# Order of work at the feed-forward entry: token copies, two sums and the final norm moved in a two-block transformer kernel

## The diff under test

The eight token copies come ahead of the root on ScalarE, in all four feed-forwards; they had stood behind it, four on each side of a weight split. VectorE forms T1 and T3 before it takes the reciprocal, T1 after four copies and T3 after eight; T2 and T4 stay behind the first two gate evictions. In ffn0 the final root's reciprocal and the eight final gains leave the gate and up pairs and stand among the evictions of the first group's down products, one gain ahead of each.

```diff
@@ formed_sums_dve
-        dve.wait_ge(S("formed_base"), KT * f + KT)
         for name in names:
             p0, p1, after = sums[name]
+            dve.wait_ge(S("formed_base"), KT * f + (QT if name == "T1" else KT))
             if name in ("T2", "T4"):
                 dve.wait_ge(S("formed_sum"), 4 * f + after)
             nc.vector.tensor_tensor(t(name), p0, p1, ALU.subtract).then_inc(S("formed_sum"), 1)
@@ ffn_act
+        formed_base_act(act, f, range(KT))
         late_root_act(act, f"ffn{f}")
-        formed_base_act(act, f, range(0, 4))
         split_high(act, FIRST[f"ffn{f}"] + 2)
-        formed_base_act(act, f, range(4, KT))
@@ ffn_dve
+        formed_sums_dve(dve, f, ("T1", "T3"))
         late_scale_dve(dve, f"ffn{f}")
...
                     if p_ == 0:
-                        formed_sums_dve(dve, f, ("T1", "T3", "T2", "T4"))
+                        formed_sums_dve(dve, f, ("T2", "T4"))
                     if following:
                         seven_sums_dve(dve, following)
-                if f == 0 and t0 == 0 and p_:
-                    for m in ((), (0, 1), (2, 3, 4), (5, 6, 7))[p_]:
-                        final_gain_dve(dve, m)
...
-                if f == 0 and t0 + p_ == 0:
-                    dve.wait_ge(S("norm_root"), roots_before["ffn0"] + 2)
-                    step(dve, nc.vector.reciprocal(rstd[:, 0:SEQ], rstd[:, 0:SEQ]))
             for m in range(KT):
+                if f == 0 and t0 == 0:
+                    if m == 0:
+                        dve.wait_ge(S("norm_root"), roots_before["ffn0"] + 2)
+                        step(dve, nc.vector.reciprocal(rstd[:, 0:SEQ], rstd[:, 0:SEQ]))
+                    final_gain_dve(dve, m)
                 u = BLOCKS[b0 + 2 * pairs].unit0 + m
                 dve.wait_ge(S("unit_done"), u + 1)
```

## What the kernel has to compute

```python
def rms_norm_2(x, g):
    xf = x.astype(jnp.float32)
    y = xf * lax.rsqrt(jnp.mean(xf * xf, axis=-1, keepdims=True) + NORM_EPS)
    return (y * g.astype(jnp.float32)).astype(x.dtype)

def swiglu(x, w_gate, w_up, w_down):
    return (jax.nn.silu(x @ w_gate) * (x @ w_up)) @ w_down

# D_MODEL = 1024, D_FF = 2816, SEQ = 512, DEPTH = 2
for layer in range(DEPTH):
    x = x + 0.5 * swiglu(rms_norm_2(x, ffn1_norm[layer]), ffn1_w_gate[layer], ffn1_w_up[layer], ffn1_w_down[layer])
    ...  # mixer or gated convolution
    x = x + 0.5 * swiglu(rms_norm_2(x, ffn2_norm[layer]), ffn2_w_gate[layer], ffn2_w_up[layer], ffn2_w_down[layer])
```

## The kernel as it stood

| what | value |
|---|---|
| time, median of 3 | 2489.15 us (2488.98 to 2489.92) |
| profiled execution | 2488.68 us, span 2486.9 us |
| TensorE busy | 2435.4 us (98%) |
| VectorE, ScalarE, GpSimd busy | 1266.2, 1027.0, 1327.5 us |
| ffn0, first product on the new tokens | starts at 698.98 us |
| ffn0, split of the second up block on ScalarE | starts at 731.17 us |
| ffn0, reciprocal of the final root on VectorE | starts at 731.92 us, 3.34 us |
| ffn0, first eviction of a down product | starts at 797.93 us |
| then one eviction each | 5.44 us, VectorE idle for 4.75 of them |

### One profiled run, no edit

One profiled execution on the slowest core, in us unless ns is written; L12 is line 12 of the kernel. 1 busy time (PEld: TensorE's weight loads), 2 busy tenths in 40 slices (PEclk: granted clock), 3 DMA queues, 4 the chain that ended last, 5 costly groups with the idle time before them and its releaser, 6 DMA issues.

```text
span 2486.9 us, 33245 instructions
## 1 busy us (share of the span) xinstructions
PE 2435.4 (98%) x13271; PEld 2025.8 (81%) x13271; DVE 1266.2 (51%) x2236; ACT 1027.0 (41%) x1658; POOL 1327.5 (53%) x1010
## 2 busy tenths in 40 slices
PE   8999989999999999999999999999999999999999
PEld 7899868876677888877688888888888888888887
DVE  5676445245586353556573535572625543644443
ACT  4433443346563343437553434442424312533332
POOL 4233345322257676633176767576766544567673
PEclk9999999999999999999999999999999999999999
DMA  4223103210133232322123232323232332232322
GB/s 139 67 69 95 43 18 120 85 52 18 51 109 102 86 118 85 100 64 75 44 94 118 85 106 94 106 85 116 88 104 88 114 102 88 82 119 85 119 85 85
DMA packets 215875, 217.79 MB, mean 88 GB/s; under 512 B 10615, under 2 KB 213106, under 8 KB 215722
## 3 DMA queue, kind: packets, MB, share of 16 engines
q1 hardware_dynamic: 215520, 215.61, 27.4%
q10 hardware_dynamic: 202, 0.06, 0.0%
HBM read 213.53 MB, written 2.12 MB: 87 GB/s over the span
## 4 chain that ended last, share of the span: by engine, by line
PE 88%; DVE 5%; ACT 3%; POOL 2%; issue 1%; DMA 0%; SPq 0%; DVEq 0%; ACTq 0%; POOLq 0%
PE ps L682 53%; PE ps L558 9%; PE ps L675 6%; PE ps L560 5%; PE ps L685 5%; PE ps L679 2%; POOL wl L656 1%; ACT wh L637 1%; PE ps L1038 1%; PE ps L1075 1%; DVE tsum L614 1%; PE ps L1057 1%; PE ps L2347 1%; PE ps L2408 1%; PE ps L1848 1%
## 5 line engine op out<-in xcount | busy, mean ns | idle before, releaser
L656 POOL TENSOR_TENSOR wl<-raw,wh 128x512 fp32r<-128x512 f32 (+1 forms) x650 | 860.1, 1355 | 1078.1 <-ACT wh L637 1064.6
L682 PE MATMUL ps<-N,wh 128*128 128x512 f32 x2208 | 685.1, 392 | 2.6 <-POOL wl L656 2.6
L682 PEld LDWEIGHTS ps<-N,wh 128*128 128x128 f32 x2208 | 410.8, 187 | 94.5 <-issue 4.2
L637 ACT ACTIVATE wh<-raw 128x2048 fp32r<-128x2048 f32 (+5 forms) x182 | 311.3, 1711 | 422.3 <-PE ps L682 332.6
L682 PE MATMUL ps<-N,wl 128*128 128x512 f32 (+1 forms) x1104 | 430.4, 390 | 0.0
L682 PE MATMUL ps<-GH,wh 128*128 128x512 f32 x824 | 323.1, 392 | 0.0
L682 PE MATMUL ps<-GH,wl 128*128 128x512 f32 x824 | 320.7, 389 | 0.0
L682 PE MATMUL ps<-GL,wh 128*128 128x512 f32 x824 | 320.6, 389 | 0.0
L682 PEld LDWEIGHTS ps<-N,wl 128*128 128x128 f32 (+1 forms) x1104 | 207.0, 188 | 44.4
L1314 DVE SCALAR_TENSOR_TENSOR H<-ps,H 128x512 f32<-128x512 f32 x96 | 66.3, 691 | 311.2 <-PE ps L682 311.2
L682 PEld LDWEIGHTS ps<-GH,wh 128*128 128x128 f32 x824 | 154.7, 188 | 32.6 <-issue 1.0
(11 more groups left out here) (468 smaller groups left out, 4774.5 us busy)
## 6 DMA issues: line engine op xcount, KB each, us to landing
raw<-in_ffn_w_gate SPq DMA_DIRECT2D x44, 1024.0 KB, 5.3
raw<-in_ffn_w_up SPq DMA_DIRECT2D x44, 1024.0 KB, 5.3
raw<-in_ffn_w_down SPq DMA_DIRECT2D x32, 1024.0 KB, 5.1
raw<-in_w_in_ab SPq DMA_DIRECT2D x15, 1024.0 KB, 5.5
raw<-in_w_in_cd SPq DMA_DIRECT2D x14, 1024.0 KB, 5.0
raw<-in_ffn_w_down SPq DMA_DIRECT2D x16, 768.0 KB, 4.9
raw<-in_c_w_in SPq DMA_DIRECT2D x12, 1024.0 KB, 5.1
raw<-in_w_out_ab SPq DMA_DIRECT2D x8, 512.0 KB, 3.4
```

What stands on the lines that cost most here:

```text
L637: nc.scalar.activation(wh[:, b % 2, 0:k, 0:w], raw[:, b % 2, 0:k, 0:w], ACT.Copy).then_inc(S("weights_high"), 1)
L656: nc.gpsimd.tensor_tensor(wl[:, b % 2, ks, 0:w], raw[:, b % 2, ks, 0:w], wh[:, b % 2, ks, 0:w].bitcast(F32), ALU.subtract).then_inc(S("wei ...
L682: last = nc.tensor.matmul(ps[0:m1 - m0, bank, 0:SEQ], w[:, s, k, m0:m1], x(k), start=start, stop=stop)
```

## Expected

The prediction took TensorE to bound the kernel, so only its waits count; some 5 to 6.5 us saved at the first feed-forward's entry, nothing like it in the other three, gave 2483.0 us, 0.25% faster, range 2481.6 to 2485.2.

## Timing with the edit

About level: a run takes 0.32% less time than it did.

The changed kernel takes 2481.31 us, the median of 8 runs (2478.99 to 2486.32), against 2489.53 us for the kernel before (8 runs, 2487.78 to 2495.95). The ratio is 0.9968, with a 95% interval of 0.9958 to 0.9977: 0.32% faster. The medians differ by 8.2 us.

The account below looks back on a forecast made before the run.

Parts of the forecast that it names:

- only waits of TensorE count: Whole kernel: TensorE, busy 2435.4 of 2486.9 us, runs matmuls back to back where the change acts unless an operand is late.
- 1.9 us for these low parts: First feed-forward entry: up products scaled some 5 us earlier, so the second up block's split comes sooner and 1.9 us go.
- some 5 to 6.5 us: First feed-forward entry: 28 matmuls at 0.21 us are 6 us, less about 1 us for two extra sum matmuls.
- 4.8 us of idle time: 100 us from the first feed-forward entry: TensorE idles 4.87 us, of which the chain of other engines explains 4.8.
- equal stretches (463 against 435): 100 us of the fourth feed-forward, without final norm, hold 28 more matmuls than 100 us from the first feed-forward's entry.
- nothing like it in the other three: Other three feed-forwards: no gain like the first one's 5 to 6.5 us is to be had.
- so nothing changes there: Other feed-forwards: the root comes about 4 us later, but its reader's bank is not wanted for 8 more.
- the 1.5 and the 1.4 us: First feed-forward: moving the final reciprocal (3.34 us) and 3.49 us of gains to the down products removes both waits.
- The strongest case against: First gain and reciprocal hold up a down product's eviction, later root delays three entries: about 2494 us; chance of slower 0.04.

## Looking back

### Why the prediction was right for the first feed-forward and wrong for the other three

The forecast was 2483.0 us, 0.25% faster, with a range of 2481.6 to 2485.2. The kernel takes 2481.31 us, 0.32% faster: the way was right, and the fast end of the range lies 0.3 us above the result. That is less than the times can tell apart, but the stretches below, which repeat to 0.04 us, show a term of 1.55 us that the forecast put at nothing.

1. **Right: only waits of TensorE count, and those of the first feed-forward's entry go.** The main cause of the gain is that VectorE reaches the up products of ffn0 earlier: 10.65 us after the norm's sum matmul, where it took 16.60. ScalarE's split of the second up block follows 5.95 us earlier, and GpSimd's low parts of it are ready when TensorE asks. The waits of TensorE vanish: 1.9 us for these low parts, 1.5 for a low part of a summed weight, 1.4 for a copy of a product. The stretch from the sum matmul to the second eviction of the first down products, two marks that TensorE sets, falls from 93.45 to 87.13 us. The forecast spoke of "some 5 to 6.5 us"; it is 6.32. With the token copies and sums moved alone (T1's shorter wait among it) the stretch took 88.44 us, with the final norm moved alone 90.90.

2. **Right: 4.8 us of idle time stand for more than 4.8 us.** The forecast counted matmuls in equal stretches (463 against 435) instead of idle time. A wait costs more than its idle time. In the kernel before, TensorE meets the first of these waits at the second up block:

```profile
733.22 0.39 PE L682 MATMUL ps<-N,wl 128*128 128x512 f32 x1
734.58 0.70 PE L682 MATMUL ps<-N,wh 128*128 128x512 f32 x2 [0.97 <-POOL wl L656]
735.12 0.40 PE L682 MATMUL ps<-N,wl 128*128 128x512 f32 x1
```

   From one product with a weight's low part (wl) to the next, with two of its high part (wh) between, it is 1.90 us here, where it is 0.68 without a wait (the 24 matmuls of a down product take 5.44 us, 0.23 each). So 1.22 us are lost, and the idle time in brackets is 0.97. A matmul's record lasts 0.39 us where the step to the next is 0.23, which hides 0.16 of the loss, and the second wh product comes 0.09 us late as well. The three low-part waits together cost 2.76 us by this count, with 1.94 us of idle time.

   The Trainium skill says in "Perfetto Trace Analysis" (Identifying the Most-Contended Engine) that matmul busy time is not a good measure of how close a kernel is to the roofline, because the instructions are pipelined. The trace agrees that it misleads: 4.87 us of idle time beside the busy time stood for 6.32 us that could be had.

3. **Wrong, and the step that failed: the other three feed-forwards were put at nothing.** The forecast found "nothing like it in the other three", and of the root that comes later there it said "so nothing changes there". They gave 0.53, 0.52 and 0.50 us, 1.55 together. That is the miss: 2489.5 less 6.32 would have been 2483.2 us, inside the range; with the 1.55 the gain is 7.87 us. The sign stood in the forecast's own count of ffn3, an idle time of 0.23 us. It is one wait for a low part of the second up block:

```profile
2163.63 0.39 PE L682 MATMUL ps<-N,wl 128*128 128x512 f32 x1
2164.25 0.73 PE L682 MATMUL ps<-N,wh 128*128 128x512 f32 x2 [0.23 <-POOL wl L656]
2164.81 0.40 PE L682 MATMUL ps<-N,wl 128*128 128x512 f32 x1
```

   From wl to wl it is 1.18 us in place of 0.68, so this wait costs 0.50 us, all that ffn3 gained. It goes once ScalarE splits the second up block earlier. In ffn2 the split started 22.64 us after the sum matmul before and starts at 19.50 after; 21.38 was already enough. That is what the smallest edit of the diff gives, which the forecast passed over: T1 waits for four token copies in place of eight. With that wait alone changed, and nothing moved, ffn1 to ffn3 took 91.72 to 91.74 us where they took 92.24 to 92.27; with the norm moved and the wait left long, 92.24 to 92.28. The short wait does not help everywhere: with the copies early but T1 and T3 behind the gate evictions the split stayed at 22.69 us, and ffn1 and ffn2 at 92.29 and 92.32. Whether the early copies and sums would do without it was not tried; an estimate from the starts in ffn2 (split at about 20 us) says that they would.

4. **Half right: what the moved norm brings.** The forecast gave both the 1.5 and the 1.4 us to the reciprocal and to the 3.49 us of gains (two) ahead of an up product. The 1.4 us are the gains', but those of the next pair: in the kernel before, three gains take 5.19 us from 766.33 us on, and TensorE waits for the copy until 774.25. With the token copies and sums moved and the norm left in place, 1.3 us of this wait and 1.31 us of the stretch remained. That the term came out is owed to all eight gains being moved. The 1.5 us go with either half, and the reciprocal's own place is worth nothing once the sums are early: with the reciprocal alone put back the stretch stayed at 87.13 us.

```profile
766.33 5.19 DVE L859 SCALAR_TENSOR_TENSOR H<-H,gain,rstd 128x512 f32<-128x512 f32 x3
...
774.25 0.47 PE L558 MATMUL ps<-tparts,swh 128*128 128x512 f32 x1 [1.39 <-ACT xs L571]
```

5. **Right: the later root is harmless.** The reciprocal of ffn2 starts 5.83 us after the sum matmul, where it was 1.79, and the stretch is shorter all the same. The strongest case against, that gains and reciprocal hold up an eviction, came true in part and cost nothing: the first eviction of ffn0 comes 1.56 us late, 3.88 us ahead of the second where the step is 5.44, but no wait of TensorE follows, and the second eviction waits 2.22 us for TensorE again.

### What to carry to other kernels

An engine that is far from full can still set the pace through one chain. Here VectorE's work ahead of an up product delayed ScalarE's split, that delayed GpSimd's low parts, and TensorE stood still; so work that nobody awaits belongs where its engine idles and no such chain starts behind it. Measure a gain of this size between two marks that the bottleneck engine sets, not by its idle time: a wait costs more than the idle time shows, and rows with almost none (0.23 us here) can hold half a microsecond each. And when one half of a change is undone for an experiment, look whether a wait of it was left in: here T1's short wait was, and alone it gave 0.5 us in each of three feed-forwards.

### What the runs showed of the hardware

**A clock that moved by itself.** The profiled execution of the kernel after reached its first ffn0 sum matmul at 714.96 us and that of before at 709.92, though the work up to there is the same; the eight profiles lie between 709.16 and 714.96. The busy table of the two shows the place where most of it was lost. Before, and then after:

```profile
50.00:60.00 10.00, 9.28 (x82) 8.37 (x81) 3.61 (x8) 2.74 (x5) 4.36 (x4) 1.00 0.21 73
60.00:70.00 10.00, 10.00 (x91) 8.89 (x90) 5.16 (x11) 2.63 (x10) 0.67 (x1) 1.00 0.35 107
```

```profile
50.00:60.00 10.00, 9.28 (x76) 8.33 (x76) 4.45 (x9) 2.74 (x5) 5.03 (x4) 0.90 0.11 39
60.00:70.00 10.00, 10.00 (x58) 9.11 (x56) 2.71 (x8) 1.63 (x6) 0.00 (x0) 0.58 0.36 107
```

The granted clock averaged 0.58 of full speed from 60 to 70 us, so part of that was at the lower of its two levels (1.2 and 2.4 GHz); 58 matmuls ran in place of 91. It had begun to fall in the ten us before (0.90), and ahead of that, from 40 to 50 us, TensorE was busy for 10.00 of 10 us at full clock in both, with 81 and 80 matmuls. What made it fall in one execution and not in the other stays open. It hides gains of this size: the eight times of the kernel after are 2479.0 to 2480.3 us at a mean clock of 0.996 to 0.997, 2482.3 at 0.995 and 2484.7 to 2486.3 at 0.994. Between the two profiles it makes 5.04 us more ahead of ffn0, and 1.24 less between the sum matmuls of the mixer's norm and of ffn1 (granted clock 0.97 before and 1.00 after from 1080 to 1140 us); with the 7.87 us that is, to 0.1 us, the 4.0 us by which the spans differ.

**VectorE and GpSimd slow each other.** With the norm moved to the down products and the entry as before (T1 with its short wait), T1, which began just ahead of GpSimd's low parts, took 1.21 us, and T3 of the same form, which began among them, 2.10. Four low parts took 7.96 us beside VectorE's subtractions, where four in ffn3 of the kernel before took 5.05 beside VectorE additions that read one of their inputs from PSUM (ps). The timeline of the kernel with the norm moved:

```profile
720.72 1.21 DVE L614 TENSOR_TENSOR tsum<-bf 128x1024 f32<-128x1024 f32 x1
723.31 2.10 DVE L614 TENSOR_TENSOR tsum<-bf 128x1024 f32<-128x1024 f32 x1 [1.38 <-ACT bf L603]
737.33 3.70 DVE L624 TENSOR_TENSOR tparts<-tsum,tparts 128x1024 fp32r<-128x1024 f32 x2 [2.06 <-ACT tparts L619]
...
720.90 7.89 POOL L656 TENSOR_TENSOR wl<-raw,wh 128x512 fp32r<-128x512 f32 x4 [8.29 <-ACT wh L637]
736.43 7.96 POOL L656 TENSOR_TENSOR wl<-raw,wh 128x512 fp32r<-128x512 f32 x4 [7.63 <-ACT wh L637]
```

The low parts that TensorE waits for in ffn0 show what this costs. In the kernel before, the final reciprocal (one input) ran beside the first of the four, and they took 6.97 us. With the norm moved alone and T1's long wait kept, VectorE came to its subtractions sooner, the four took 7.95 us, and TensorE waited 2.6 us for them in place of 1.9. The Trainium skill states in "SBUF — State Buffer" (Who interferes with whom) that a VectorE instruction with two inputs in SBUF contends with a GpSimd instruction that reads SBUF. The trace agrees: T3 and the low parts both read two SBUF tiles.
